# Placing the experts' back products in twos behind every second matrix piece

### Which function is being tuned?

```python
def expert_choice_moe(h, w_router, w_gate_e, w_up_e, w_down_e):
    ...
    cap = EC_CAPACITY * s // N_EXPERTS            # 2 * 512 // 16 = 64
    affinity = jax.nn.softmax((h @ w_router).astype(jnp.float32), axis=-1)
    top_aff, idx = lax.top_k(jnp.swapaxes(affinity, 1, 2), cap)
    xe = h[bidx, idx]
    hid = jax.nn.silu(jnp.einsum('becd,edf->becf', xe, w_gate_e)) * jnp.einsum('becd,edf->becf', xe, w_up_e)
    ye = jnp.einsum('becf,efd->becd', hid, w_down_e)
    return jnp.zeros_like(h).at[bidx, idx].add(ye * top_aff[..., None].astype(ye.dtype))
```

### Which lines change?

For every pair but the first of a layer, the eight back products of the pair before stood one behind each of the gate pieces 2 to 7 and the up pieces 0 and 1. They now stand in twos: behind gate pieces 3, 5 and 7 and behind up piece 1. The matmuls, their operands and their waits are the same.

```diff
                         matrix_step(i, 0, 0, XE[parity], k)
                         if first and k in (1, 3):
                             first_tokens(2 + k // 2)
-                        if not first and k >= 2:
+                        if not first and k % 2 and k > 1:
+                            back_step(i - 1, k - 3)
                             back_step(i - 1, k - 2)
                     for k in range(KD):
                         matrix_step(i, KD, 2, XE[parity], k)
-                        if not first and k < 2:
-                            back_step(i - 1, KD - 2 + k)
+                        if not first and k == 1:
+                            back_step(i - 1, KD - 2)
+                            back_step(i - 1, KD - 1)
                         if not final and k >= 2 and k < 7:
```

### Where does the old version spend its time?

The page is one execution under the profiler, slowest core; times in us unless marked ns, Lnnn a source line. Parts: engine busy times, 40 slices in busy tenths (PEclk is TensorE's granted clock), DMA queues, the critical chain, the costliest instruction groups (busy, mean ns, idle before and its releaser), DMA issues. The chain is left out here.

```text
span 3710.3 us, 44635 instructions
## 1 busy us (share of the span) xinstructions
PE 3504.9 (94%) x16784; PEld 2375.7 (64%) x16784; DVE 1728.1 (47%) x2908; ACT 1142.2 (31%) x1792; POOL 41.5 (1%) x20
## 2 busy tenths in 40 slices
PE   8899999979999999989998999999988997999997
PEld 6678877855788886747875434437746885444336
DVE  6665545378665538565334111137656334111116
ACT  5632223147422224365322000013355322000003
POOL 0000000022000000000000000000000000000000
PEclk9999999989999999989998999999989998999998
DMA  4223323120133231211225999971211324999991
GB/s 151 88 91 96 96 91 96 51 93 2 69 96 96 96 96 50 87 41 66 94 84 229 414 422 422 422 322 60 86 60 40 99 71 171 400 421 422 422 400 57
DMA packets 113080, 618.76 MB, mean 167 GB/s; under 512 B 12780, under 2 KB 13300, under 8 KB 63544
## 3 DMA queue, kind: packets, MB, share of 16 engines
q1 hardware_dynamic: 112952, 617.04, 44.0%
HBM read 614.81 MB, written 4.28 MB: 167 GB/s over the span
## 5 line engine op out<-in xcount | busy, mean ns | idle before, releaser
L398 PE MATMUL PS<-WK_r,RING_r 128*128 128x512 f32 x1920 | 749.6, 390 | 0.0
L396 PE MATMUL PS<-WK_r 128*128 128x512 f32 x1448 | 566.3, 391 | 0.0
L398 PEld LDWEIGHTS PS<-WK_r,RING_r 128*128 128x128 f32 x1920 | 360.3, 188 | 77.7
L390 ACT ACTIVATE WK_r<-RING 128x1024 fp32r<-128x1024 f32 x212 | 223.4, 1054 | 450.3 <-PE PS L398 369.8
L397 PE MATMUL PS<-HT_r,WK_r 128*128 128x512 f32 (+1 forms) x896 | 349.5, 390 | 0.0
L393 DVE TENSOR_TENSOR RING_r<-RING,WK_r 128x1024 fp32r<-128x1024 f32 x212 | 259.1, 1222 | 185.2 <-ACT WK_r L390 185.1
L396 PEld LDWEIGHTS PS<-WK_r 128*128 128x128 f32 x1448 | 271.7, 188 | 57.4 <-issue 0.5
L397 PE MATMUL PS<-HT_r,RING_r 128*128 128x512 f32 (+1 forms) x752 | 295.9, 393 | 0.0
L2479 PE MATMUL PS<-AR,WK 128*64 128x512 f32 x1152 | 264.0, 598 | 0.0
L398 PE MATMUL PS<-AR_r,RING_r 128*128 128x512 f32 x672 | 262.6, 391 | 0.0
L393 DVE TENSOR_TENSOR RING_r<-RING,RING_r 128x1280 fp32r<-128x1280 f32 (+2 forms) x96 | 132.5, 1381 | 274.2 <-ACT RING_r L390 274.2
(11 more groups left out here) (450 smaller groups left out, 5296.0 us busy)
## 6 DMA issues: line engine op xcount, KB each, us to landing
AR<-moe SPq DMA_DIRECT2D x192, 1024.0 KB, 13.4
RING<-moe SPq DMA_DIRECT2D x160, 1024.0 KB, 13.6
RING<-ff_in SPq DMA_DIRECT2D x96, 512.0 KB, 3.5
RING<-branch SPq DMA_DIRECT2D x64, 640.0 KB, 3.9
WK<-moe SPq DMA_DIRECT2D x32, 1024.0 KB, 13.9
RING<-ff_out SPq DMA_DIRECT2D x48, 512.0 KB, 3.5
RING<-mix_in SPq DMA_DIRECT2D x44, 512.0 KB, 3.6
RING<-ple SPq DMA_DIRECT2D x16, 640.0 KB, 5.4
```

The source lines that it names most:

```text
L390: return nc.scalar.activation(r(out), x, ACT.Copy)
L396: nc.tensor.matmul(out, r(w_high), r(x_high), start=start, stop=False)
L398: return nc.tensor.matmul(out, r(w_low), r(x_high), start=False, stop=stop)
```

### How long did it take before?

| | |
|---|---|
| median of 3 runs | 3707.64 us (3706.45 to 3708.91) |
| the profiled execution's own time | 3712.06 us |
| span in the trace | 3710.3 us |
| granted TensorE clock, mean of the span | 0.964 |
| TensorE busy | 3504.9 us, 94% of the span |
| expert stage of layer 1, 2,100 to 2,400 us: TensorE busy, clock, DMA share, rate | 59.78 us of every 60, 1.00, 1.01, 421 to 422 GB/s |
| expert stage of layer 2, 3,220 to 3,580 us: the same | 59.78 us of every 60, 1.00, 1.01, 421 to 422 GB/s |
| TensorE's waits that the trace names, 3,150 to 3,600 us | 2.5 us in all |

### What did the forecast say?

TensorE was taken to set the pace of both expert stages, with the DMA full too at 422 GB/s. Keeping 7 us in layer 2 and 9 in layer 1, together 16 us, gave 3691.6 us, predicted as 3692, range 3687 to 3700 us.

### Did it help?

Change in run time: -0.33%.

| | before | after |
|---|---|---|
| median | 3707.07 us (6 runs) | 3695.61 us (6 runs) |
| lowest to highest | 3706.13 to 3709.11 us | 3693.51 to 3697.18 us |
| ratio to before, 95% interval | | 0.9967 [0.9956, 0.9977] |
| the profiled execution's own time | 3712.06 us | 3695.56 us |
| span in the trace | 3710.3 us | 3693.8 us |

The kernel is 11.5 us faster (0.33%). The "selection" is the small product behind down piece 1 of each pair; it occurs once per pair, so its starts measure a pair. Every pair in the loop takes 1.35 us less, but the last pair of each layer takes 0.8 to 0.9 us more.

What follows compares the result with a forecast made beforehand.

Steps and rivals of the forecast that it cites:

- What a two saves: Both expert stages, TensorE: each two saves 0.81 - 0.46 = 0.35 us; 56 twos make 19.6 us, 9.8 us per layer.
- the wait inside a two costs nothing: Inside each two on TensorE: the wait is for an addition due two pieces earlier, so it was expected to cost nothing.
- What can be kept: End of each layer's expert stage: loads come no sooner, so 7 us is kept in layer 2, 9 in layer 1.
- the 9 us: Layer 1's expert stage: 9 us of the saving kept, because its loads were said to have landed faster.
- The forecast rival: Each of 14 pairs: TensorE stops on unlanded pieces, its clock falls, 1.7 us lost; 3715 us; chance of slower 0.03.
- The other rival: Inside each two: the wait breaks the pipelining, only the entry is saved, 0.15 us a two; 3699 us; no separate chance.

### Why was the prediction right, and where it was too high?

The main cause of the measured 11.5 us is a cheaper way into and out of the back products on TensorE, worth 1.35 us in each of 7 pairs of 2 layers, 19 us. The ring of weight pieces (12 slots of 1 MB, filled ahead of TensorE) let about 14 us of that through.

**What a two saves.** The forecast was that a lone back product costs 0.81 us, a second one right behind it only 0.46 us, so each two (two back products, one behind the other) saves 0.35 us, 19.6 us in all. The rows give 2.53 - 1.73 = 0.80 us for the lone one, so 0.34 us a two and 19 us in all; the slip changes little, because the loads cap the gain. The term held: the trace after shows 1.35 us a pair, 0.34 us a two. A lone product paid 0.15 us on entry (a piece of 1.72 us was followed by its back product after 1.87 us), and 0.33 us instead of 0.23 us both between its two matmuls and on the way back. The Trainium skill, TensorEngine Tiling (Array Packing), "Key Properties", says that changing the tiling mode drains TensorE; the trace agrees, since the pieces use half the array's columns for each expert and the back products all of them, and the extra time stands at just these changes. The back products differ from the pieces in type as well (float32r against float32), but the type does not explain the entry: the token products, which pick the tokens of the next pair, use all columns in plain float32, and in the trace before the first of them follows a piece after 2334.26 - 2332.39 = 1.87 us too. The timeline before, a back product that stands between pieces starting at 2255.45 and 2257.98 us, then a piece and a token product:

```profile
2257.32 0.50 PE L2493 MATMUL PS<-WK_r,HT_r 128*128 128x512 f32 x1
2257.65 0.40 PE L2494 MATMUL PS<-WK_r,HT_r 128*128 128x512 f32 x1
...
2332.39 1.94 PE L2479 MATMUL PS<-AR,WK 128*64 128x512 f32 x8
2334.26 1.16 PE L2459 MATMUL PS<-WK 128*128 128x128 f32 x8
```

The forecast that the wait inside a two costs nothing held too: its matmuls follow at 0.23 to 0.24 us.

**What can be kept.** The forecast was that loads do not come sooner, so that the last piece's landing caps the gain: 7 us kept in layer 2, 9 us in layer 1. Layer 2 kept 7.2 us from the first selection (the small product that occurs once per pair) to the last piece. Layer 1 kept 7.1 us, and this is the term that was mis-sized: the 9 us rested on loads that land faster in layer 1, and they do not; over the last pair they took 14.7 us from issue to landing on average in either layer before the change. The rows of layer 1's last load stood in the trace of before (timeline, and DMA issue of that load):

```profile
2454.56 0.33 SPq L2442 DMA_DIRECT2D WK<-moe  x1
...
2479.46 1.89 PE L2479 MATMUL PS<-WK 128*64 128x512 f32 x8
```

```profile
WK<-moe SPq DMA_DIRECT2D x1, 1024.0 KB, 17.9
```

The load landed at 2454.56 + 17.9 = 2472.5 us and was used at 2479.46 us: 7.0 us of slack, not 9. With it the sum would have been 14 us, to 3693.6 us; the traces' two stages give 14.3 us. The timed 11.5 us (8.5 to 16.3 us by the interval) is lower still; those 3 us are within the interval. Outside the two stages, where the change alters nothing, the six traced executions took between 2866.1 and 2872.3 us, so a difference of this size comes about without the change; which part of the kernel it belongs to was not settled.

**That it is the landing.** Counted from the start of a layer's first piece, the last piece landed after 457.7 us (layer 1) and 457.1 us (layer 2) before the change, and after 457.5 and 457.3 us with it. Four further runs point the same way. With the last 12 loads of each layer halved, the changed kernel took 3683.0 us and no stop was left, while the kernel before took 3708.8 us with those halved loads and 3708.7 us without. With the twos undone in the last pair alone, the kernel took 3694.2 us and the stage ended at the same point. With the back products in fours, which shortened a pair by another 0.8 us, it ended there again (411.5 and 411.7 us from the first selection to the last piece, against 411.9 and 411.8). In these last two runs the last piece again landed after 457.0 to 457.9 us. With the change alone TensorE lost 2.0 us in layer 1 and 2.2 us in layer 2 at up pieces 4 to 7 of the last pair (a pair's pieces are eight of the gate, eight of the up and eight of the down matrix, counted from 0): in layer 2 before the change, up piece 7 had 7.5 us between landing and use, no more than the last piece with its 7.6 us. How the slack goes is seen in the landing times of loads (those into the slots named AR), in 50 us stretches from 3,200 and from 3,540 us, first before:

```profile
AR<-moe SPq DMA_DIRECT2D x11, 1024.0 KB, 13.9
...
AR<-moe SPq DMA_DIRECT2D x12, 1024.0 KB, 15.1
```

then after:

```profile
AR<-moe SPq DMA_DIRECT2D x7, 1024.0 KB, 14.9
...
AR<-moe SPq DMA_DIRECT2D x11, 1024.0 KB, 25.7
```

TensorE frees slots sooner, so loads are issued sooner, but the DMA moves 422 GB/s in either kernel, so they only queue for longer. The Trainium skill, DMA: Bandwidth & Descriptors, "Where 436 GB/s comes from", gives 435 GB/s as the ceiling of the ports into SBUF; the 422 GB/s here, 97% of it, agree with a DMA that has nothing left to give.

**The way to the other side.** The forecast rival, that a starved TensorE stops in every pair and its clock falls at each stop, did not occur: the stops come only in the last pair, 0.3 to 0.6 us each, and the granted clock stays at 1.00 over 2,100 to 2,400 and 3,230 to 3,530 us. The other rival, 0.15 us a two, is ruled out by 0.34.

### What carries over to other kernels?

Where products of another array shape stand between matmuls, look for the price of each change of shape (here 0.34 us for the way there and back); putting the odd ones next to each other saves it. Before you count on the sum, look for a second engine that is full at the same time: a ring that was filled in advance lets the faster one run ahead only by its slack, which is read per stage as use minus landing, at the last pieces and the one with the least. Here a further saving on TensorE beyond it did not shorten the stage.

### What did the runs show of the hardware?

In the last pair of a layer TensorE idles twice for about 1 us, behind the up pieces and behind the transposes, and its granted clock may be low right after. The stretch of the first down piece, before the change (layer 1; length, TensorE busy time and count, clock, DMA share, GB/s):

```profile
2464.61:2468.02 3.41, 3.41 (x9) 0.51 1.01 416
```

and with the halved loads after the change (layers 1 and 2; all engines):

```profile
2453.14:2454.91 1.77, 1.77 (x9) 0.63 (x11) 0.00 (x0) 0.00 (x0) 0.00 (x0) 1.00 0.45 178
3575.74:3577.51 1.77, 1.77 (x9) 0.63 (x10) 0.00 (x0) 0.00 (x0) 0.00 (x0) 1.00 0.51 206
```

At 0.51, the lower of the two levels (1.2 GHz), the piece takes 3.41 us instead of 1.77, 1.6 us more. The same two idle times come before it in both kernels, yet the clock fell in both layers before and after the change and with the fours, in one of two layers in the kernel before with the halved loads, and in none with the halved loads after the change or with the last pair's twos undone. What decides it was not tested. Where the landings set the end, it costs nothing: with the last pair's twos undone the time saved there was spent waiting for down pieces.
